# A threshold search that counts one block on all partitions, and filler units moved between attention pairs

## What was changed

The 16-query block's 1,040 scores a row are copied by eight DMAs into a tile of 128 partitions x 130 columns. Its tally counts there; a product with a 0/1 matrix (`same16`) adds the eight partial counts of each query, and VectorE copies the total out of PSUM at the round's end. TensorE issues one such product after every 12 products of the ahead units. The fillers now stand in all pairs of 384 and 256 columns, in two of the 128 ones, and in the longer pairs other than every fifth (which leaves out the packed block); there are 26 instead of 23, so 64 units are ahead instead of 67.

```diff
+    PW16 = TP // 8
+    ROUNDS, SPACING = 33, 12
...
         def fills(x):
             m = size(teams[x][0])[0]
-            return int(m >= 512 or m == 384 and x % 2 == 0)
+            return int(128 < m <= 384 or m >= 512 and x % 5 > 0 or m == 128 and x % 2 == 0)
...
+                def total(r):
+                    pe.wait_ge(tallied, r + 1)
+                    pe.matmul(PS[:, 5, 0:1], same[:, :], part[:, :], start=True, stop=True).then_inc(totalled, 1)
...
-                for f in range(AMONG, AHEAD):
-                    unit(f)
+                pe.wait_ge(same_in, 16)
+                steps = [(f, k) for f in range(AMONG, AHEAD) for k in range(KD)]
+                for i, (f, k) in enumerate(steps):
+                    unit(f, k, k + 1)
+                    if i % SPACING == SPACING - 1 and i // SPACING < ROUNDS:
+                        total(i // SPACING)
+                for r in range(len(steps) // SPACING, ROUNDS):
+                    total(r)
...
+                pool.wait_ge(weighted, dots0[0] + len(pieces(0)) + 1)
+                for x in range(8):
+                    pool.dma_start(PACK[16 * x:16 * x + 16, :], SCORE[0:16, PW16 * x:PW16 * x + PW16]).then_inc(packed, 16)
...
-                def tally(values, op, result):
+                def tally(r, values, op, result):
+                    dve.tensor_scalar(EQ[:, 0:PW16], PACK[:, :], values(128, 0), None, op, ALU.add, accum_out=part[:, :])
+                    dve.drain().then_inc(tallied, 1)
                     for x, j in enumerate(SEL):
                         i, n, m = QB[j]
-                        dve.tensor_scalar(EQ[0:n, 0:m], scored_of(j), values(n, x), None, op, ALU.add,
-                                          accum_out=result[0:n, x:x + 1])
-                        dve.drain()
+                        if x:
+                            dve.tensor_scalar(EQ[0:n, 0:m], scored_of(j), values(n, x), None, op, ALU.add,
+                                              accum_out=result[0:n, x:x + 1])
+                            dve.drain()
+                    dve.wait_ge(totalled, r + 1)
+                    dve.tensor_copy(result[:, 0:1], PS[:, 5, 0:1])
+                    dve.drain()
...
+        "same16": (p[None, :] % 16 == p[:, None] % 16).astype(f),
```

## What the kernel has to compute

```python
def indexer_topk(qi, wi, ki_all, q_pos, n_top):          # n_top = 256
    sc = jnp.einsum('bqhd,bsd->bqhs', qi, ki_all) * (D_IDX ** -0.5)
    score = jnp.einsum('bqhs,bqh->bqs', jax.nn.relu(sc), wi)
    score = jnp.where(key_pos <= q_pos, score, -jnp.inf)
    _, idx = lax.top_k(score, n_top)
    ...
def dsa_prompt(...):       # queries in blocks of 128, the last of 16
    idx, valid = indexer_topk(...)
    sparse_attend(q, k[idx], v[idx], valid)     # softmax over the kept keys
h = rms_norm(x, norm1_g) @ w_in                 # split into p_r, p_a, g_r, g_a
```

## Where the time went without the edit

| what | value |
|---|---|
| measured time, median of 3 runs | 2842.95 us (2837.18 to 2846.02) |
| profiled execution | 2843.72 us, span 2841.9 us |
| TensorE busy over the span | 2650.7 us (93%) |
| VectorE busy over the span | 1542.5 us (54%) |
| unit products (L401) | 1440 records, 454.0 us busy |
| tallies with a trial value (L684) | 217 records, 215.7 us busy |

### Profiler output for the unedited kernel

The page is one execution under the profiler, slowest core; times in us unless marked ns, Lnnn a source line. Parts: engine busy times, 40 slices in busy tenths (PEclk is TensorE's granted clock), DMA queues, the critical chain, the costliest instruction groups (busy, mean ns, idle before and its releaser), DMA issues. The chain is left out here.

```text
span 2841.9 us, 45107 instructions
## 1 busy us (share of the span) xinstructions
PE 2650.7 (93%) x17968; PEld 1641.9 (58%) x17968; DVE 1542.5 (54%) x2834; ACT 807.5 (28%) x1791; POOL 275.1 (10%) x313
## 2 busy tenths in 40 slices
PE   8998999989986977889889999999999999999997
PEld 5554566656653323778755666655656665656664
DVE  2116888884334438667669999877843222221101
ACT  2214322015434453111111332012335321144411
POOL 0000111000000000000000222001354530000000
PEclk9998999999997985999989999999999999999999
DMA  5101111231103340000233333354366542533322
GB/s 211 33 13 38 62 64 71 83 99 36 47 24 142 120 137 16 4 26 12 93 114 117 104 104 110 102 159 136 113 203 208 184 159 98 174 110 104 132 85 75
DMA packets 86786, 278.53 MB, mean 98 GB/s; under 512 B 18488, under 2 KB 42648, under 8 KB 74224
## 3 DMA queue, kind: packets, MB, share of 16 engines
q1 hardware_dynamic: 74800, 224.58, 23.9%
q0 software_dynamic: 11776, 51.07, 5.6%
HBM read 242.72 MB, written 32.16 MB: 97 GB/s over the span
## 5 line engine op out<-in xcount | busy, mean ns | idle before, releaser
L2038 PE MATMUL tl_P<-base,tl_WU 128*128 128x368 f32 x2112 | 661.4, 475 | 6.2 <-DVE base L2405 5.1
L2038 PEld LDWEIGHTS tl_P<-base,tl_WU 128*128 128x128 f32 x2112 | 401.9, 191 | 258.9 <-issue 13.1
L401 PE MATMUL dp_PS<-base,dp_W 128*128 128x368 f32 x1440 | 454.0, 473 | 0.0
L401 PEld LDWEIGHTS dp_PS<-base,dp_W 128*128 128x128 f32 x1440 | 269.7, 190 | 162.0 <-issue 2.3
L2054 PE MATMUL tl_P<-base,tl_WD 128*128 128x368 f32 x1056 | 332.1, 473 | 0.0
L2054 PEld LDWEIGHTS tl_P<-base,tl_WD 128*128 128x128 f32 x1056 | 199.0, 190 | 125.2 <-issue 4.1
L684 DVE TENSOR_SCALAR_CACHE_REDUCE dp_EQ<-dp_SCORE,dp_trial 16x1040 f32<-16x1040 f32 (+6 forms) x217 | 215.7, 994 | 21.8 <-issue 1.3
L148 PE MATMUL pa_PG<-pa_W,base 128*128 128x402 f32 (+1 forms) x576 | 198.1, 503 | 8.2 <-DMA pa_W<-in_w_dsa 7.8
L148 PEld LDWEIGHTS pa_PG<-pa_W,base 128*128 128x128 f32 (+1 forms) x576 | 106.4, 186 | 94.9 <-issue 13.8
L2346 DVE MAX8 tl_v<-arena 128x8 f32<-128x4100 f32 x32 | 141.8, 4432 | 3.4 <-issue 1.5
L2349 DVE FIND_INDEX8 tl_i<-tl_v,arena 128x8 uint32<-128x4100 f32 x32 | 141.5, 4423 | 0.0
(11 more groups left out here) (380 smaller groups left out, 3513.1 us busy)
## 6 DMA issues: line engine op xcount, KB each, us to landing
tl_WU<-in_wu SPq DMA_DIRECT2D x66, 1024.0 KB, 4.9
tl_WD<-in_wd SPq DMA_DIRECT2D x48, 704.0 KB, 4.2
dp_W<-in_w_rw SPq DMA_DIRECT2D x15, 1024.0 KB, 5.0
arena<-in_wb SPq DMA_DIRECT2D x24, 512.0 KB, 3.8
arena<-in_wo SPq DMA_DIRECT2D x24, 512.0 KB, 3.7
gates<-dp_PX SPq DMA_DIRECT2D x16, 552.0 KB, 3.7
arena<-gates SPq DMA_DIRECT2D x48, 184.0 KB, 3.8
PM_dram<-dp_PMT SPq DMA_DIRECT2D x14, 552.0 KB, 2.7
```

Of the source, the lines that this page charges most:

```text
L401: last = pe.matmul(bank(f)[:, 0:w], W[:, t // 2 % 2, k, 128 * (t % 2):128 * (t % 2) + 128], xT[:, k, c:c + w], start=k == 0, stop=k == KD - 1)
L2038: last = pe.matmul(out[:, 0:W], WU[:, i % 2, o:o + 128], XN[:, k, :], start=k == 0, stop=k == KD - 1)
```

## On the chip

About level: a run takes 0.25% more time than it did.

The changed kernel takes 2849.11 us (median of 19 runs, 2840.27 to 2857.99) against 2842.95 us for the one before: the ratio is 1.0025, 95% interval 1.0016 to 1.0035. It is slower, by about 6 us. Its profiled execution took 2848.61 us, with a span of 2846.7 us.

A forecast was written before the change was run, and what follows sets the result against it. The prediction took VectorE's tally chain and TensorE's ahead units to bound the stage, with TensorE becoming the bound. Its terms, -17 + 35 - 23 - 4 + 3 = -6 us, gave 2837 us, range 2822 to 2852.

The forecast's parts named there:

- the sum: Whole stage: -17 + 35 - 23 - 4 + 3 = -6 us, for a forecast of 2837 us.
- the start of the pairs: Ahead of the pairs: masks done near 607 us, TensorE near 614; pairs start about 15 us earlier, half clock saves some 2.
- The strongest way to the other side: Ahead units: each total costs 1 us instead of 0.3, pairs start near 637 us, time 2860 us; no chance of its own.
- Five units leave the packed block and the long pairs, where TensorE is busy all the time: -23 us: Packed block and long pairs: taking five units out of an always busy TensorE saves 23 us.
- 8 x 4.4 = +35 us: Pairs of 384 to 128 columns: eight units come in, each adding 4.4 us (8.78 with a unit, 4.36 without).
- the clock stays up in the last pairs: -4 us: Last pairs of the block: TensorE's clock stays up, saving 4 us.
- the second key gather and a gate store are late: +3 us: End of the block: the last product comes at the very end, so these two transfers are late, costing 3 us.

## Afterwards

### Why the prediction was wrong

It said slightly faster, 2837 us within 2822 to 2852. The time, 2849.11 us, lies in that range, but on the other side of the old 2842.95. That it lies there is partly luck: up to the next stage the sum was off by 20 us (-6 forecast, +14 in the traces), and the later stages took 9 us less in these two traces.

**The main cause: the move of the fillers.** The packed tally alone made the kernel faster, 2834.92 against 2845.37 us (ratio 0.9964). The fillers' new places alone, with the old tally, made it slower, 2875.72 us (1.0105). With the packing kept, the same number of units ahead and just five fillers put back into the packed block and the long pairs, out of the shorter ones, it took 2836.28 us (0.9969), where the change as made has 1.0025 (2849.11 us). So what turned the gain into a loss is where those five units stand, and that the last of them ends the block: put back, they make the pairs 10.5 us shorter and the wait behind the last product 8.2 us shorter.

**Right: the start of the pairs.** The prediction had VectorE done near 607 us, TensorE becoming the bound and the pairs starting 15 us earlier. VectorE had the first peak at 607.9 us, and the pairs start at 612.7 instead of 630.1. A total, the product that adds up the partial counts, was estimated at 0.3 us and cost 0.21. The strongest way to the other side, totals of 1 us, did not happen. But with all units left ahead the packing alone starts the pairs only 3.0 us earlier; the other 14.4 us are the three units that were moved behind the start and have to be paid for there.

**Wrong, the step "Five units leave the packed block and the long pairs, where TensorE is busy all the time: -23 us".** A busy TensorE (54.0 of 54.0 us) was read as one whose time would be free once the unit was gone. An 896-column pair went from 10.01 to 6.89 us, 3.1 us for a unit of 4.95, mostly because two waits for ScalarE's copies (0.53 and 0.94 us) came to light behind it. The packed block gave 4.3 us, 1.8 of which the packing alone shows too (24.0 us from the first scores to the end of the first 1024-column pair before, 22.3 with the packing alone, 19.7 with the change). From the end of that first pair to the end of the last long pair that lost its unit, the pairs got 12.0 us shorter (one half unit at half clock included). That is 14.5 us for five units.

**Mis-sized: "8 x 4.4 = +35 us" with "the clock stays up in the last pairs: -4 us".** The sign was right, since the idle gaps of short pairs swallow nothing: a 384-column pair took 8.85 us with a unit and 4.36 without, with the same wait of 1.86 us ahead of its transposes. But from the end of the last 512-column pair to the block's last product the change takes 39.6 us more, not 31. The clock did rise in the stretch on the whole (0.85 from 868 to 902.6 us, 0.61 from 868 to 896.7 before), but four first halves of units fell into half-clock stretches: they took 4.33, 4.33, 3.98 and 5.08 us instead of 2.64, together 7.2 us more. At the first and the last of them the granted clock was 0.61 and 0.50, nearer to 1.2 than to 2.4 GHz, and TensorE had waited 1.4 to 1.9 us in nearly every pair since the last 512-column one.

**Mis-sized: "the second key gather and a gate store are late: +3 us".** The wait behind the last product went from 2.6 to 10.9 us, and what landed last was neither of these two. The late gate store landed after 3.2 us and held nothing up. The store of the last rows, which closes the block in both kernels, was issued 1.0 us behind the gather and landed after 9.2 us; before, with the gather long done, it landed after 2.6. In the wait the DMA moved 271 GB/s. With the last unit two pairs earlier the wait was 5.9 us and the kernel took 2842.43 us; with the last unit ahead of all 128-column pairs it was 2.6 us. The Trainium skill, "Trainium Kernel Development and Optimization", Key Constraints, says that transfers issued from the SP, ACT and POOL queues run on the same 16 DMA engines and interleave. The trace agrees with it: the row store from SP's queue took 9.2 us beside POOL's gather, 2.6 without.

**The sum.** By the trace: -17.4 (start) - 4.3 (packed block) - 12.0 (long pairs) + 39.6 (short pairs) + 8.3 (wait) = +14.2 us at the first product of the next stage, where the prediction had -6.

**Open.** The measured loss is 6 us, not 14. The later stages, with the same instructions, took 1933.3 and 1936.0 us in the two traces of the change and 1942.6 and 1940.0 in the two of before, and 1935.7 to 1939.2 in four other variants. Most of the spread arises in the recurrent stage, which took 290.3 and 291.2 us in the change and 296.6 and 293.1 before; but it took 296.1 with the packed tally and the five fillers put back, so a long one isn't the old kernel's alone. For the four variants timed together, the median less the traced time to the next stage is the same within 3.1 us (1937.5 to 1940.5); for the kernel before, timed with them, it is 1946.1 by its first trace and 1941.8 by its second. So the block accounts for the variants among each other, and the gap lies mostly in the comparison with the kernel before. Whether that is scatter between executions, or follows from how the block ends, the runs don't settle.

### What to carry to other kernels

Work moved behind a starting point makes the start earlier without being a gain: of 17.4 us here 14.4 were three units that had only changed places. A filler's worth depends on what stands before and behind it in program order: it hides a wait only if it is issued ahead of that wait, so price it by the same pair with and without it, not by the engine's idle share. Work that looks like pure load on a busy engine may be covering another engine's latency, and taking it out returns less than its duration. Don't let the last piece of filler release a large prefetch at a stage's very end, just ahead of a store that the stage must wait for: the store took 9.2 us there instead of 2.6.

### What the runs showed of the hardware

- A float32 product of 128 x 128 by 128 x 1, put into a stream of 368-column products, added 0.21 us to TensorE's stream, weight load included (7.64 us from one to the next, of which the 1.5 units between take 7.43), although its two records have 0.28 us.
- TensorE's granted clock fell to 0.61 among pairs where it had never stood idle for more than 2.0 us at a time: from 843 to 851.4 us it was busy for 6.67 of 8.4 us at 1.00, and from 851.4 to 855.8 us, wholly busy, it ran at 0.61.
- The time from the first scores to the next stage differed by 3.5 to 4 us between two traces of the same kernel (269.2 and 273.2 before, 300.8 and 304.4 after), and the later stages by 2.6 and 2.7; one trace of each does not carry a difference of some 5 us.
- A store landed late beside a key gather that had been issued about 1 us before it: the 256 KB row store took 9.2 us to land (2.6 with no gather running), and a 552 KB gate store issued 1.3 us behind the block's first gather took 9.2 us too. The last gate store, also 552 KB but issued only 0.3 us behind its gather, landed after 3.2 us.
